# A relative-position bias spread out in device memory and loaded in the weight stream, with a smaller ring of attention rows

## The edit

The skewed copy of the NSA bias is made early, from device memory to device memory: after the table is saved, ScalarE's queue issues four transfers that write 2 x 128 x 2048 floats to a new scratch tensor. The bias is then two loads of 1 MB on SyncE's list, placed ahead of `out` unit 10, into the places that x left; FFN loads follow there once the masked bias has been used. Own x becomes a load on the same list, ahead of FFN unit (1, 7). The attention rows `o_t` are a ring of four groups of two tiles and lie elsewhere, so that the place they shared with x2 (`OUT_PLACE`) can take loads until `out` unit 9. There are 29 places instead of 31, as the bias places and the x places are now the same ones. The planner chooses, among the places that are open to a load and already free, the one that closes first; before, it took the one that came free first.

```diff
@@ schedule()
+        if part == 1:
+            steps.append(("expand_bias", 0))
...
-                  ("load_bias", 0), ("hidden", 0), ("kv_out", K_W + 1), ("kv_out", V_W), ("turn_v", 2),
+                  ("hidden", 0), ("kv_out", K_W + 1), ("kv_out", V_W), ("turn_v", 2),
...
-        if x == 1:
-            steps.append(("load_own", 0))
...
+BIAS_UNIT, LAST_IN_OUT, OWN_UNIT = 10, 9, ("ff", 1, 7)
...
+    for new, unit_of in ((("bias", 0), ("out", BIAS_UNIT)), (("bias", 1), ("out", BIAS_UNIT)), (("own", 0), OWN_UNIT)):
+        loads.insert(loads.index(("w", units_at[unit_of])), new)
...
+HOME = {("bias", 0): HEAD_PLACES[0], ("bias", 1): HEAD_PLACES[1], ("own", 0): OUT_PLACE}
...
-CLOSED_AT = {TABLE_PLACE: step_at("turn_v", 0), Q_PLACE: step_at("q_scale", 0), **{place: step_at("load_bias", 0) - 0.5 for place in HEAD_PLACES},
-             TURNED_PLACE: ATTENTION, PROB_PLACE: ATTENTION, OUT_PLACE: ATTENTION}
+CLOSED_AT = {TABLE_PLACE: step_at("turn_v", 0), Q_PLACE: step_at("q_scale", 0), **{place: step_at("hidden", 0) + 0.2 for place in HEAD_PLACES},
+             TURNED_PLACE: ATTENTION, PROB_PLACE: ATTENTION, OUT_PLACE: step_at("unit", UNIT_AT["out", LAST_IN_OUT]) + 0.2}
...
-        at = min((i for i in free if USED_AT[load] < CLOSED_AT.get(i, len(SCHEDULE))), key=lambda i: free[i])
+        open_to = [i for i in free if USED_AT[load] < closed.get(i, len(SCHEDULE))]
+        now = max(now, min(free[i] for i in open_to))
+        at = HOME[load] if load in HOME else min((i for i in open_to if free[i] <= now),
+                                                 key=lambda i: (closed.get(i, len(SCHEDULE)), free[i]))
...
-        o_t = place("o_t", [P, KT, OWN], PARTS_AT + D_MODEL // 2)
+        o_t = place("o_t", [P, O_RING, 2, OWN], PROB_AT + PROBS * SEQ + 408 + 0)
...
+                if load == ("bias", 0):
+                    sp.wait_ge(bias_expanded, 64)
...
-            pool.wait_ge(bias_in, 32)
             for q in range(NSA_QUADS):
+                if q % 2 == 0:
+                    pool.wait_ge(*arrived(("bias", q // 2)))
...
-                elif step == "load_bias":
-                    act.wait_ge(*x_free(0))
-                    for load in LAST_IN_HEAD:
-                        act.wait_ge(*freed(load))
-                    for pair in range(2):
-                        rows = slice(OWN * pair, OWN * (pair + 1))
-                        act.dma_start(bias[rows, :, :], bass.AP(
-                            tab_dram, 2 * NSA_QUADS * pair * TAB,
-                            [[1, OWN], [TAB, 2 * NSA_QUADS], [1, SEQ]]))\
-                           .then_inc(bias_in, 16)
-                elif step == "load_own":
-                    act.wait_ge(*parts_free)
-                    act.dma_start(x2[:, :], x_own).then_inc(own_in, 16)
+                elif step == "expand_bias":
+                    act.wait_ge(tab_saved, 16)
+                    for half in range(2):
+                        for pair in range(2):
+                            act.dma_start(bias_dram.ap()[half, OWN * pair:OWN * (pair + 1), :].rearrange(
+                                "p (i k) -> p i k", k=SEQ), bass.AP(
+                                tab_dram, (2 * NSA_QUADS * pair + NSA_QUADS * half) * TAB,
+                                [[1, OWN], [TAB, NSA_QUADS], [1, SEQ]])).then_inc(bias_expanded, 16)
...
+                        if g >= O_RING:
+
+                            act.wait_ge(unit_done, UNIT_AT["out", 2 * (g - O_RING) + 1] + 1)
...
-                    dve.wait_ge(own_in, 16)
+                    dve.wait_ge(*arrived(("own", 0)))
```

More of the change, by code:

```diff
@@ L102 @@
 PROBS = 6
+O_RING = 4
 GROUP_ENDS = {LAST_Y[g] + END_LAG: g for g in range(len(GROUPS))}
@@ L232 @@
 LAST_IN_PARTS = dict(zip(SPLIT_UNITS[PARTS:], SPLIT_UNITS))
+BIAS_USES = [LAST_Y[5 + 2 * n] for n in range(2)]
+BIAS_UNIT, LAST_IN_OUT, OWN_UNIT = 10, 9, ("ff", 1, 7)
 def stream():
     loads, used_at = [], {}
+    units_at = {of: w for w, of in enumerate(UNITS)}
     for at, (step, n) in enumerate(SCHEDULE):
@@ L249, in stream @@
             new += [("cmp", 2 * n), ("cmp", 2 * n + 1)]
+        elif step == "attend" and n in BIAS_USES:
+            used_at["bias", BIAS_USES.index(n)] = at
+        elif step == "x2" and n == 1:
+            used_at["own", 0] = at
         elif step == "final":
@@ L277 @@
 V_PLACES = [RING + 7, RING + 8]
-BIAS_PLACES = [RING + 9, RING + 10]
 PROB_PLACES = [RING + 11 + i for i in range(4)]
-TURNED_PLACE, PROB_PLACE, OUT_PLACE, BIAS_B_PLACE = [RING + 15 + i for i in range(4)]
-BLOCK_PLACES = [RING + 19 + i for i in range(2)]
+TURNED_PLACE, PROB_PLACE, OUT_PLACE, BIAS_B_PLACE = [RING + 9, RING + 10, RING + 15, RING + 16]
+BLOCK_PLACES = [RING + 17 + i for i in range(2)]
+HOME = {("bias", 0): HEAD_PLACES[0], ("bias", 1): HEAD_PLACES[1], ("own", 0): OUT_PLACE}
 PROB_PLACES[0] = BIAS_B_PLACE
-LATE_PLACES = list(range(RING, RING + 21))
+LATE_PLACES = list(range(RING, RING + 19))
 KV_END = step_at("unit", SPLIT_UNITS[-1])
@@ L292 @@
            **{place: step_at("hidden", 1) + 1 + 0.1 * i for i, place in enumerate(BLOCK_PLACES)},
-           **{place: step_at("attend", LAST_Y[5 + 2 * i] + 1) + 2 for i, place in enumerate(BIAS_PLACES)},
            **{place: step_at("attend", ATT_STEPS - 1) + 2 + 0.1 * i for i, place in enumerate(PROB_PLACES)},
            BIAS_B_PLACE: step_at("attend", N_SWA // 2) + 1}
-CLOSED_AT = {TABLE_PLACE: step_at("turn_v", 0), Q_PLACE: step_at("q_scale", 0), **{place: step_at("load_bias", 0) - 0.5 for place in HEAD_PLACES},
-             TURNED_PLACE: ATTENTION, PROB_PLACE: ATTENTION, OUT_PLACE: ATTENTION}
+CLOSED_AT = {TABLE_PLACE: step_at("turn_v", 0), Q_PLACE: step_at("q_scale", 0), **{place: step_at("hidden", 0) + 0.2 for place in HEAD_PLACES},
+             TURNED_PLACE: ATTENTION, PROB_PLACE: ATTENTION, OUT_PLACE: step_at("unit", UNIT_AT["out", LAST_IN_OUT]) + 0.2}
 def places():
-    free, last = dict(FREE_AT), {}
+    free, last, closed = dict(FREE_AT), {}, dict(CLOSED_AT)
+    now = min(free.values())
     slot, turn, before, ready = {}, {}, {}, {}
     for load in STREAM:
-        at = min((i for i in free if USED_AT[load] < CLOSED_AT.get(i, len(SCHEDULE))), key=lambda i: free[i])
+        open_to = [i for i in free if USED_AT[load] < closed.get(i, len(SCHEDULE))]
+        now = max(now, min(free[i] for i in open_to))
+        at = HOME[load] if load in HOME else min((i for i in open_to if free[i] <= now),
+                                                 key=lambda i: (closed.get(i, len(SCHEDULE)), free[i]))
         slot[load], before[load], ready[load] = at, last.get(at), free[at]
@@ L308, in places @@
         free[at], last[at] = USED_AT[load] + 0.5, load
+        if load in HOME:
+            closed[at] = len(SCHEDULE) if load[0] == "bias" else 0
     return slot, turn, before, ready
 RAW_SLOT, RAW_TURN, LAST_IN_RAW, READY_AT = places()
-LAST_IN_HEAD = [max((load for load in STREAM if RAW_SLOT[load] == place), key=lambda load: USED_AT[load])
-                for place in HEAD_PLACES]
 def bucket_of_distance():
@@ L328, in build @@
     tab_dram = nc.dram_tensor("tab_scratch", [NSA_HEADS, TAB], F32)
+    bias_dram = nc.dram_tensor("bias_scratch", [2, P, UNIT], F32)
     with ExitStack() as ctx:
@@ L403, in build @@
         for i in range(2):
-            raw_extra[BIAS_PLACES[i]] = place(f"raw_bias{i}", [P, UNIT], X_AT + UNIT * i)
             raw_extra[BLOCK_PLACES[i]] = place(f"raw_block{i}", [P, UNIT], X_AT + X_SIZE + UNIT * i)
@@ L444, in slot @@
         def slot(load):
+            if load == ("own", 0):
+                return x2[:, :]
+            if load[0] == "bias":
+                return bias[:, NSA_QUADS * load[1]:NSA_QUADS * (load[1] + 1), :].rearrange("p i k -> p (i k)")
             at = RAW_SLOT[load]
@@ L508, in build @@
         rel_made, tab_done, tab_copied, tab_saved = (sem(n) for n in ("rel_made", "tab_done", "tab_copied", "tab_saved"))
-        own_in, bias_in, bias_b_in = sem("own_in"), sem("bias_in"), sem("bias_b_in")
+        bias_expanded, bias_b_in = sem("bias_expanded"), sem("bias_b_in")
         masks_added = sem("masks_added")
@@ L558, in build @@
                      **{at: [(hidden_done, 4)] for at in BLOCK_PLACES},
-                     **{at: [(masked, 2 * LAST_Y[5 + 2 * i] + 2)] for i, at in enumerate(BIAS_PLACES)},
-                     **{at: [(valued, N_DOUBLES)] for at in PROB_PLACES[1:]}, BIAS_B_PLACE: [(masked, N_SWA)]}
+                     **{at: [(valued, N_DOUBLES)] for at in PROB_PLACES[1:3]},
+                     PROB_PLACES[3]: [(unit_done, UNIT_AT["out", KT - 1] + 1)], BIAS_B_PLACE: [(masked, N_SWA)]}
         def freed(load):
@@ L567, in freed @@
                     "cmp": (hidden_done, n + 1),
+                    "bias": (masked, 2 * BIAS_USES[n % 2] + 2), "own": (x2_made, 2),
                     "g_final": (yg_made, 2)}[kind]
@@ L581, in source @@
                 return {"onehot": lambda: onehot, "x": lambda: x_t[n], "cmp": lambda: w_cmp[n],
```

(7 more changed lines are left out.)

## The program it belongs to

```python
def layer(x):                       # x (512, 2048)
    h = rms_norm(x, norm_mix)
    q_a, k_c, v_c, k_s, v_s, k_w, v_w, g_a, q_b, k_b, v_b = split_columns(h @ w_in + b_in)
    # 16 heads "NSA": branches s and w over 512 keys, c over 31 compressed keys; gates mix the three
    # 16 heads "SWA": branch b, the last 128 keys, with sinks
    #   every branch: softmax(q k^T / 8 + bias_table[t5_bucket(distance), head])
    x = x + concatenate([o_a, o_b]) @ w_out
    h = rms_norm(x, norm_ffn)
    x = x + (silu(h @ w_gate) * (h @ w_up)) @ w_down
    return rms_norm(x, norm_final)
```

## The kernel as it stood

| | |
|---|---|
| median of 3 runs | 676.05 us (674.74 to 695.29) |
| profiled execution | 674.69 us, span 672.9 us on the slowest core |
| spans of the eight cores | 666.1 to 672.9 us |
| PE busy | 532.4 us (79%) |
| VectorE, ScalarE, GpSimd busy | 137.8, 119.9, 16.2 us |
| moved by DMA | 201.22 MB, mean 299 GB/s |
| chain that ended last | DMA 52%, PE 44% |

### One profiled run, no edit

The page is one execution under the profiler, slowest core; times in us unless marked ns, Lnnn a source line. Parts: engine busy times, 40 slices in busy tenths (PEclk is TensorE's granted clock), DMA queues, the critical chain, the costliest instruction groups (busy, mean ns, idle before and its releaser), DMA issues.

```text
span 672.9 us, 6106 instructions; the slowest of 8 cores (666.1 to 672.9 us)
## 1 busy us (share of the span) xinstructions
PE 532.4 (79%) x2528; PEld 257.5 (38%) x2528; DVE 137.8 (20%) x277; ACT 119.9 (18%) x235; POOL 16.2 (2%) x28
## 2 busy tenths in 40 slices
PE   3799999999997679999999666666667666575664
PEld 2578886866686235443333111111111111111111
DVE  2665642165311455420000000000000000000002
ACT  3544231211224435431000000000000100000001
POOL 0000000000300140000000000000000000000000
PEclk9899999999998669999999899999999999989997
DMA  6997645784999996989999999999999999999993
GB/s 152 329 319 275 229 152 165 263 263 116 303 335 307 328 314 247 308 290 334 331 348 340 340 336 319 347 348 346 346 316 344 348 347 343 315 346 337 348 343 148
DMA packets 31640, 201.22 MB, mean 299 GB/s; under 512 B 3531, under 2 KB 4811, under 8 KB 9724
## 3 DMA queue, kind: packets, MB, share of 16 engines
q1 hardware_dynamic: 29324, 197.37, 87.4%
q10 hardware_dynamic: 2288, 3.46, 2.1%
HBM read 200.24 MB, written 0.58 MB: 298 GB/s over the span
## 4 chain that ended last, share of the span: by engine, by line
DMA 52%; PE 44%; DVE 1%; ACT 1%; POOL 1%; SPq 0%; issue 0%; ACTq 0%
PE bank L1086 42%; DMA raw<-w_ff 15%; DMA raw_bias<-w_down 10%; DMA raw_block<-w_ff 10%; DMA raw<-w_down 10%; DMA bias<-tab_scratch 6%; DMA raw<-w_kv 2%; PE bank L1232 2%; DMA raw<-x_t 1%; POOL bias L629 0%; DVE w_lo L860 0%; ACT w_hi L647 0%; DVE prob L931 0%; DVE stat_sum L928 0%; PE bank L1358 0%
## 5 line engine op out<-in xcount | busy, mean ns | idle before, releaser
L1086 PE MATMUL bank<-x_lo,w_hi 128*128 128x512 f32 (+1 forms) x224 | 86.3, 385 | 16.0 <-DVE w_lo L894 12.2
L1086 PE MATMUL bank<-raw,x_g 128*64 128x512 f32 x320 | 75.4, 600 | 22.2 <-DMA raw<-w_ff 22.1
L1086 PE MATMUL bank<-x_hi,w_lo 128*128 128x512 f32 (+1 forms) x224 | 84.9, 379 | 0.0
L1086 PE MATMUL bank<-x_hi,w_hi 128*128 128x512 f32 (+1 forms) x224 | 84.7, 378 | 0.0
L1086 PE MATMUL bank<-raw,h_act 128*64 128x512 f32 x152 | 37.9, 620 | 21.6 <-DMA raw<-w_down 21.6
L1086 PEld LDWEIGHTS bank<-x_lo,w_hi 128*128 128x128 f32 x224 | 43.0, 192 | 28.5 <-DVE w_lo L894 12.6
L1058 DVE TENSOR_TENSOR h_act<-silu,bank 128x256 f32<-128x256 f32 x11 | 4.6, 421 | 221.2 <-ACT silu L824 221.2
L1086 PEld LDWEIGHTS bank<-raw,x_g 128*64 128x64 f32 x320 | 20.8, 136 | 71.6 <-DMA raw<-w_ff 40.5
L1086 PEld LDWEIGHTS bank<-x_hi,w_hi 128*128 128x128 f32 x224 | 42.9, 192 | 7.9
L1086 PEld LDWEIGHTS bank<-x_hi,w_lo 128*128 128x128 f32 x224 | 42.9, 192 | 7.8 <-issue 0.2
L860 DVE TENSOR_TENSOR w_lo<-raw,w_hi 128x1536 fp32r<-128x1536 f32 (+1 forms) x14 | 23.5, 1681 | 53.8 <-ACT w_hi L647 53.8
(11 more groups left out here) (182 smaller groups left out, 523.1 us busy)
## 6 DMA issues: line engine op xcount, KB each, us to landing
raw<-w_ff SPq DMA_DIRECT2D x40, 1024.0 KB, 32.4
raw<-w_down SPq DMA_DIRECT2D x19, 1024.0 KB, 33.0
raw<-w_q SPq DMA_DIRECT2D x14, 1024.0 KB, 11.7
raw_prob<-w_ff SPq DMA_DIRECT2D x13, 1024.0 KB, 32.6
raw<-w_out SPq DMA_DIRECT2D x10, 1024.0 KB, 18.1
raw<-w_kv SPq DMA_DIRECT2D x12, 768.0 KB, 14.5
raw_bias<-w_ff SPq DMA_DIRECT2D x8, 1024.0 KB, 33.5
raw_parts<-w_ff SPq DMA_DIRECT2D x8, 1024.0 KB, 33.2
```

Source lines behind the costliest of these rows:

```text
L1086: return nc.tensor.matmul(dst, lhs, rhs, start=start, stop=stop, skip_group_check=True)
```

## Forecast, written ahead of the run

From 348 us on the kernel was taken as bound by its weight transfers. Idle filled in attention -9.6, place and planner -3, expansion +2: about -10.5 us, or 665.5 us, range 658 to 674.

## On the chip

Run time went down by 1.3%.

The changed kernel took 666.42 us (median; the undisturbed runs lie from 666.09 to 666.64), the kernel before 674.74 and 676.05 us in its undisturbed runs. The ratio is 0.9866, with a 95% interval from 0.9837 to 0.9894: about 9 us faster, clear of noise and inside 2%. (In some executions one die runs at a lower clock and the time is some 20 us longer, before and after alike; the ratios here leave those runs out.) On a third chip the changed kernel measured 0.9836 [0.9788, 0.9884].

The account below looks back on a forecast made before the run.

Parts of the forecast that it names:

- the likeliest case: For the whole kernel, a time within 2% of the kernel before, chance 0.66.
- the half that was assumed: From 348 us on, bound by weight transfers, PE was said to have half its time to spare.
- The bias near 222 us, before the SWA steps end: As a load in stream order the big bias would land near 222 us, where it had landed at 233.1.
- Attention and the `out` units end some 10 us earlier: With the earlier bias, attention and the `out` units end some 10 us earlier and free their places earlier.
- -9.6 us of idle filled: In attention, from 240 to 300 us, 9.6 us of DMA engine idle time would be filled.
- a few us: Before 170 us, the planner should fill a few us of idle.
- -3 us for place and planner: The place of `o_t` holds one more MB, about 3 us at 332 GB/s; the sum took -3 with the planner.
- +2 us for the expansion: From about 46 us, copying 2 MB in and out takes 6 to 12 us, mostly in idle time; +2 us net.
- The way to end slower: Own x behind fifteen FFN loads takes 33 us; residual add waits some 20 us, DMA idles: about 690 us; slower by over 2%: 0.06.

## Afterwards

### Why the time was foreseen and half of the mechanism was not

**The main cause.** The time fell because NSA attention, and with it the `out` units, came to their end earlier; what follows is a stretch of weight transfers that hardly changes on one chip. From the first residual add (which follows the last `out` unit) to the end the cores took 371.5 us (mean of eight) before and 370.6 after, while the add itself moved from 298.0 to 289.9 us: 8.1 of the 9.0 us by which the spans fell. The test of it: the changed kernel with its new places and ring, but with the bias loaded in the old way (two 1 MB transfers in rows of 2 KB on ScalarE's queue, masks only after both), took 685.63 us in its one undisturbed run, on a chip on which the kernel before took 681.6 and the changed one 670.4. Its masks started at 239.0 us, the add came at 305.6, 15.4 us after that of the changed kernel traced on the same chip, and the mean span was 14.7 us longer. So the earlier bias is the main cause. New places and a new planner without it gave no net gain there; but that kernel also issued its bias 8 us later than the kernel before (201.3 against 193.3 us, mean of eight, on two chips), so the run does not show that the places are worth nothing.

**The forecast time held.** 665.5 us against 666.42, a fall of 10.5 us foreseen and about 9 measured, within 2% as the likeliest case said. From 348 us on the transfers set the pace, with a DMA share of 1.00 before and after, but PE had less to spare than the half that was assumed: it was busy for 195.8 of the 292 us from 348 to 640 (kernel before, mean of eight).

**"The bias near 222 us, before the SWA steps end": right in effect, too late in time.** Its first half landed near 211 us: it was issued at 196.7 us and took 14.5. The old load was no later in its issue (195.5 us). It was slow in flight, 37.6 us, and I had not asked why. From 195 to 217 us the DMA engines took 583 packets of 2.0 KB on average from ScalarE's queue for 781 of 7.3 KB from SyncE's, one part in six by bytes (1.16 of 6.89 MB); from 217 to 233 us it was 535 packets for 530, turn and turn about by count. The Trainium skill, "DMA: Bandwidth & Descriptors", section "Queues, rings and completion order", says that an engine goes round the queues that have work, a packet at a time; the counts agree with such turns, though they don't show what one turn holds. Either cure sufficed: rows of 2 KB in line with the weights (transfers of 0.5 MB) landed in 15.6 to 20.0 us, rows of 8 KB on the second queue (1 MB) in 11.6 to 14.8.

**"Attention and the `out` units end some 10 us earlier": right, 8.1 us, but by two parts that I had not told apart.** The masks could start 20 us earlier, yet the first NSA step came only 3.0 us earlier (232.4 to 229.4, mean of eight), as it now stands behind the SWA steps. The other 5.1 us lie in the NSA stretch itself, 65.6 us before and 60.5 after (first step to the add). Before, on the slowest core, VectorE waited 9.0 us for masks that GpSimd was still adding, and PE's granted clock was still 0.50 from 240 to 245 us, the lower of its two levels; after, on the slowest core, the mean from 235 to 240 us was 0.92. Of these two the runs show only that they left together; what each is worth stays open. With skewed halves by heads on ScalarE's queue, the second masked only at 241.8 us, the stretch was also 60.3 us; with both transfers waited for it was 65.4.

**"-9.6 us of idle filled": the step that failed.** The prediction took the gain to be the idle time of the DMA engines from 240 to 300 us, all of it filled. They did not fill it: their share there, mean of eight cores, rose from 0.854 to 0.895, which is 2.5 us of 60. More was won ahead of attention, where the prediction had only "a few us": from 120 to 170 us, with the new places, the share rose from 0.653 to 0.776, which is 6.2 us. The two stages on the slowest core, before and then after (busy us of PE, PE's weight loads, VectorE, ScalarE and GpSimd; granted clock, DMA share, GB/s):

```profile
120.00:170.00 50.00, 50.00 (x249) 34.84 (x248) 24.65 (x23) 8.33 (x7) 0.00 (x0) 1.00 0.67 212
240.00:300.00 60.00, 59.25 (x400) 27.68 (x402) 25.66 (x94) 24.59 (x78) 3.88 (x7) 0.95 0.84 286
```

```profile
120.00:170.00 50.00, 50.00 (x248) 34.85 (x247) 25.40 (x23) 8.32 (x7) 0.00 (x0) 1.00 0.78 238
240.00:300.00 60.00, 59.76 (x406) 28.02 (x404) 23.71 (x87) 23.70 (x70) 0.00 (x0) 1.00 0.89 286
```

By 300 us a core had moved 83.8 MB on average instead of 78.9; 2.1 MB of that is the copy, and the 2.8 MB left are 8 us at 341 GB/s, the gain seen from the side of the transfers. They run out of free places in both kernels, and what they have loaded when places run out is what PE has used plus what the places hold. So I read the gain as the time by which PE is further on, 8.1 us. That is argued from the traces; no run holds PE's position fixed. With the old bias load in the new kernel it showed from the other side: that kernel had the same lead from 120 to 170 us (242.0 GB/s, the changed kernel 243.6 on that chip, the kernel before 206.1 on the first) and lost it, with a share of 0.07 from 245 to 255 us and 18.1 us idle from 240 to 300, where the changed kernel on that chip had 4.8. That 9.6 lay near 8.1 was chance.

**"-3 us for place and planner": open.** The lead was there: with the old places the cores moved 1.7 MB less from 120 to 170 us. It is lost when the bias comes late, as just said. With an early bias at least a part of it seems to last: the changed kernel with the old places had moved 82.4 MB by 300 us, against 83.7 in the changed kernel on another chip and 83.0 in the kernel with the copied bias on ScalarE's queue on the same chip. It measured 0.9924 [0.9897, 0.995], against 0.9866 and 0.9836 with the new places on two other chips, and 676.1 us against 674.9 on its own. So the places may be worth 1 us or several; the intervals on one chip overlap, and no run of the changed kernel itself stands beside it there.

**"+2 us for the expansion": too much.** The DMA share from 80 to 100 us rose from 0.35 to 0.77 and PE did not wait there: it was busy for all of the 20 us in both. PE's long unbroken stretch of the projection, from about 25 to 148 us, took 122.5 us before and 122.9 after (mean of eight), 0.4 us more and not 2. The kernel without the copy, with the bias read in rows of 2 KB in line, was not faster (0.9908, on another chip).

**The way to end slower did not come.** On the slowest core own x was issued at 278.7 us and landed after 9.3, not 33, before the add at 289.8. I had taken the 33 us from the stretch with all places in use; just here the engines had idled (0.40 from 275 to 280 us), so little stood ahead of it. Own x with its time to landing, and then the stages around it:

```profile
x<-x_own SPq DMA_DIRECT2D x1, 512.0 KB, 9.3
```

```profile
275.00:280.00 5.00, 5.00 (x51) 2.97 (x51) 2.90 (x12) 3.08 (x9) 0.00 (x0) 1.00 0.40 110
280.00:285.00 5.00, 5.00 (x40) 2.42 (x38) 0.00 (x0) 1.08 (x2) 0.00 (x0) 1.00 1.01 315
```

### What to carry to other kernels

Where a stream of weights is limited by free places in one stage and by bandwidth afterwards, look for the moment at which the compute engine is through the first stage: here a shift of 15.4 us moved the end by 14.7, and one of 8.1 moved it by 9.0. The idle time of the DMA engines in that stage alone did not tell it (2.5 us); if idle time is counted, it has to be counted over all stages up to that moment, and a lead won earlier can be lost again. A late transfer may have been issued in time and be slow in flight; compare packets and bytes of the two queues over its flight, and try small rows in line with the large ones, or make them large. A transfer split by the order of its use lets work start on the first half: with the skewed load on ScalarE's queue in halves by heads the masks started at 221.4 us, with the same load in two pieces that were both waited for at 239.0 (on two chips, the second issued some 3 us later).

### What the runs showed of the hardware that I had not expected

- The second of two 1 MB loads in rows of 2 KB took 37.6 us, in another kernel 37.2, on a queue of its own beside a busy queue of 8 KB rows. Within that busy queue the same 2 MB, as four transfers issued from 198.8 to 202.8 us, took at most 20.0 us each. For small rows the second queue was no faster lane here.
- The time to landing follows how full the queue is: 9.3 us for 0.5 MB after the engines had idled, 14.5 us for 1 MB issued at 197 us, 30 to 36 us for 1 MB once all places were in use.
- Spans differ between chips by more than this change: the same kernel before ran in 674.7 to 676.1 us on one chip and in 680 to 684 on two others, whose cores moved 338 GB/s or less in the bandwidth-bound stretch where the first moved 341. The changed kernel's span less add was 370.6 us on the first chip and 375.2 on the third.
